# FFN weights in half slabs with a ring of six slots and a load one half slab ahead, in a hybrid decoder layer on 8 cores

**Profile.** The page is one execution under the profiler, slowest core; times in us unless marked ns, Lnnn a source line. Parts: engine busy times, 40 slices in busy tenths (PEclk is TensorE's granted clock), DMA queues, the critical chain, the costliest instruction groups (busy, mean ns, idle before and its releaser), DMA issues.

```text
span 7862.5 us, 70965 instructions; the slowest of 8 cores (7738.7 to 7862.5 us)
## 1 busy us (share of the span) xinstructions
PE 5283.0 (67%) x22432; PEld 2260.3 (29%) x22432; DVE 3447.1 (44%) x7258; ACT 1184.7 (15%) x2708; POOL 893.5 (11%) x622
## 2 busy tenths in 40 slices
PE   0674878778778778443444444678778878887887
PEld 0331323323223223111222222233333333333332
DVE  2333333344444444224333333355556546654555
ACT  0111111111111111112333333000000010001000
POOL 0000111221221221110000000011111101110111
PEclk9766777888888888675556666899889988998998
DMA  4101000000000000000000000857765785667665
GB/s 59 43 33 9 1 1 1 1 1 1 1 1 1 1 1 1 11 10 5 1 1 1 1 1 1 129 97 127 136 112 103 123 150 97 104 121 129 117 106 109
DMA packets 342170, 381.03 MB, mean 48 GB/s; under 512 B 95664, under 2 KB 309040, under 8 KB 335536
## 3 DMA queue, kind: packets, MB, share of 16 engines
q0 software_dynamic: 242496, 323.01, 24.8%
q1 hardware_dynamic: 99312, 53.50, 2.6%
HBM read 682.70 MB, written 16.78 MB: 89 GB/s over the span
## 4 chain that ended last, share of the span: by engine, by line
PE 47%; DVE 22%; DMA 14%; issue 7%; ACT 5%; POOL 2%; SPq 1%; DVEq 1%; ACTq 0%; POOLq 0%
PE psS L268 36%; DMA wb<-w_up 12%; PE psB L268 5%; PE psA L268 4%; DVE MT L290 4%; DVE tg L293 4%; PE psT L271 2%; ACT Pb L281 2%; DVE yacc L290 2%; DVE tg L287 2%; DVE st L842 2%; SPq L260 1%; POOL gtmp L290 1%; DVE yg L290 1%; DVEq L136 1%
## 5 line engine op out<-in xcount | busy, mean ns | idle before, releaser
L268 PE MATMUL psS<-Bst,MT 128*128 128x512 bf16 x5760 | 1597.5, 419 | 194.8 <-DVE MT L290 194.8
L268 PE MATMUL psS<-hn2T,wb 128*128 128x512 bf16 x5632 | 1319.8, 398 | 200.5 <-DMA wb<-w_up 196.0
L299 DVE CAST Bst<-psS 128x512 bf16<-128x512 f32 x640 | 433.9, 690 | 1309.1 <-PE psS L268 1306.6
L268 PEld LDWEIGHTS psS<-Bst,MT 128*128 128x128 bf16 x5760 | 602.9, 105 | 1047.4 <-issue 616.0
L268 PEld LDWEIGHTS psS<-hn2T,wb 128*128 128x128 bf16 x5632 | 569.4, 102 | 943.9 <-issue 343.0
L297 ACT CAST Bst<-psS 128x512 bf16<-128x512 f32 x640 | 374.7, 587 | 1883.1 <-PE psS L268 1883.1
L271 PE MATMUL psT<-ident_b,Pb 128*128 128x128 bf16 x1088 | 146.7, 305 | 633.6 <-ACT Pb L281 597.9
L293 DVE SCALAR_TENSOR_TENSOR tg<-psS,convw,tg 128x511 f32<-128x511 f32 x704 | 527.4, 749 | 76.0 <-DVE tg L287 2.3
L268 PE MATMUL psA<-wb,gb 128*128 128x512 bf16 x1408 | 404.2, 407 | 193.8 <-POOL gb L290 186.3
L287 DVE TENSOR_SCALAR tg<-psS,convw,convb 128x512 f32<-128x512 f32 x352 | 285.1, 810 | 512.1 <-PE psS L268 508.9
L281 ACT ACTIVATE sgt<-tg 128x512 f32<-128x512 f32 x176 | 111.1, 631 | 2232.0 <-DVE tg L293 1655.3
(11 more groups left out here) (228 smaller groups left out, 4734.6 us busy)
## 6 DMA issues: line engine op xcount, KB each, us to landing
wb<-w_up POOLq DMA_DIRECT2D x88, 2048.0 KB, 20.7
wb<-w_down POOLq DMA_DIRECT2D x44, 2048.0 KB, 17.1
wb<-w_out POOLq DMA_DIRECT2D x16, 2048.0 KB, 35.0
xb<-x SPq DMA_DIRECT2D x16, 1024.0 KB, 4.9
hT<-x SPq DMA_DIRECT2D x16, 1024.0 KB, 16.3
out<-hT SPq DMA_DIRECT2D x16, 1024.0 KB, 8.4
w_inS<-w_in POOLq DMA_DIRECT2D x16, 464.0 KB, 27.5
w_gluS<-w_glu POOLq DMA_DIRECT2D x8, 256.0 KB, 9.9
```

The source lines that it names most:

```text
L268: P.add('pe', lambda e: e.matmul(o, lhsT, rhs, start=start, stop=stop), r=r, w=w)
L299: P.add(eng, lambda e: e.tensor_copy(o, in_), r=r, w=w)
```

**Starting point.**

- median of 2 runs: 7875.35 us (7786.09 to 7964.62)
- the profiled execution, its own time: 7864.04 us
- span of its cores: 7738.7 to 7862.5 us
- mean granted TensorE clock, by die: 0.809 and 0.792
- busy share of the span: PE 67%, DVE 44%, ACT 15%, POOL 11%
- weight queue: 323.01 MB, 24.8% of the DMA engines' span
- chain that ended last: PE 47%, DVE 22%, DMA 14%

**Computes.**

```python
def _conv_ffn(h, w_up, conv_w, conv_b, w_down):
    a = h @ w_up                                  # (2048, 2048) @ (2048, 11264)
    a = lax.conv_general_dilated(a, conv_w[:, None, :], window_strides=(1,),
                                 padding=[(CONV_WIDTH - 1, 0)],
                                 dimension_numbers=('NWC', 'WIO', 'NWC'),
                                 feature_group_count=2 * D_FF) + conv_b
    gate, val = jnp.split(a, 2, axis=-1)
    return (jax.nn.silu(gate) * val) @ w_down     # (2048, 5632) @ (5632, 2048)

# in reference():
        h = h + y @ w_out[l]
        h = h + _conv_ffn(_rmsnorm(h, ffn_norm_w[l]), ffn_w_up[l], ffn_conv_w[l],
                          ffn_conv_b[l], ffn_w_down[l])
    return _rmsnorm(h, final_norm_w)
```

**Modification.** A slab now has 256 hidden columns instead of 512, and there are 22 for each group of tokens. Each of the three buffers is seen as two slots of 1 MB, six in all, and three are used for each half slab. The loads of half slab hs + 1 are issued in POOL's order ahead of the work of half slab hs. An output tile of w_down now gets two matmuls instead of four before DVE adds it to hT, and there are 16 such tiles for each half slab. The loads of w_out still take a whole buffer, and now wait for both of its slots.

```diff
--- before.py
+++ after.py
@@ -893,11 +893,13 @@
     sgt = sb("sgt", [128, 512], F32, 200 * KB)
     wbc = [0]
 
+    hwc = [0]
+
     def next_wb(src_ap, view4=False):
         n = wbc[0] % 3
         wbc[0] += 1
-        dst = wbufs[n][:].rearrange("p (a b) c -> p a (b c)", a=4) if view4 else wbufs[n][:]
-        wdma(dst, src_ap, 'wb%d' % n, ('wb', n), r=['phaseD1_done'])
+        P.dma('pool', lambda e: e.dma_start(out=wbufs[n][:], in_=src_ap), 'wo%d' % n, r=['phaseD1_done'],
+              w=[('wb', 2 * n), ('wb', 2 * n + 1)])
         return n
 
     def conv_evac(ps, pk, cidx, G, dst, dkey):
@@ -926,7 +928,7 @@
                 pk, pt = ('A', psA) if j % 2 == 0 else ('B', psB)
                 for k in range(16):
                     src = ysT if k < 8 else ymT
-                    rk = [('wb', n)]
+                    rk = [('wb', 2 * n), ('wb', 2 * n + 1)]
                     rk += [('ysT', k, G)] if k < 8 else [('ymT', k - 8, i)]
                     mm(pt[:], src[:, k % 8, i * 128:(i + 1) * 128], wbufs[n][:, k, :], k == 0, k == 15,
                        rk + ['phaseD1_done'], [pk])
@@ -939,33 +941,51 @@
             transpose_to(hn2_tm, 16, lambda k, j=j: hn2T[:, k, j * 128:(j + 1) * 128], lambda k: fnw[:, k:k + 1],
                          ['hn2_tm'], lambda k, j=j: ('hn2T', k, j))
         h2k = [('hn2T', k, j) for k in range(16) for j in range(4)]
-        for s_ in range(11):
-            ng = next_wb(w_up[:, s_ * 512:(s_ + 1) * 512].rearrange("(k p) n -> p k n", p=128))
-            nv = next_wb(w_up[:, DFF + s_ * 512:DFF + (s_ + 1) * 512].rearrange("(k p) n -> p k n", p=128))
-            nd = next_wb(w_down[s_ * 512:(s_ + 1) * 512, :].rearrange("(f p) n -> p f n", p=128), view4=True)
-            gq = s_ % 2
-            for ft in range(4):
-                f = s_ * 4 + ft
+        def hview(n, kind):
+            flat = wbufs[n // 2][:].rearrange("p k c -> p (k c)")[:, (n % 2) * 4096:(n % 2 + 1) * 4096]
+            if kind == 'up':
+                return flat.rearrange("p (k c) -> p k c", k=16)
+            return flat.rearrange("p (f c) -> p f c", f=2)
+
+        def issue_half(hs):
+            ns = []
+            for kind, src in (('up', w_up[:, hs * 256:(hs + 1) * 256].rearrange("(k p) n -> p k n", p=128)),
+                              ('up', w_up[:, DFF + hs * 256:DFF + (hs + 1) * 256].rearrange("(k p) n -> p k n", p=128)),
+                              ('dn', w_down[hs * 256:(hs + 1) * 256, :].rearrange("(f p) n -> p f n", p=128))):
+                n = hwc[0] % 6
+                hwc[0] += 1
+                wdma(hview(n, kind), src, 'wh%d' % n, ('wb', n), r=['phaseD1_done'])
+                ns.append(n)
+            return ns
+
+        nxt = issue_half(0)
+        for hs in range(22):
+            ng, nv, nd = nxt
+            if hs < 21:
+                nxt = issue_half(hs + 1)
+            gq = hs % 2
+            wgv, wvv, wdv = hview(ng, 'up'), hview(nv, 'up'), hview(nd, 'dn')
+            for ft in range(2):
+                f = hs * 2 + ft
                 cg, cv = 2 * (ft % 2), 2 * (ft % 2) + 1
                 for k in range(16):
-                    mm(SQ(cg), wbufs[ng][:, k, ft * 128:(ft + 1) * 128], hn2T[:, k, :], k == 0, k == 15,
+                    mm(SQ(cg), wgv[:, k, ft * 128:(ft + 1) * 128], hn2T[:, k, :], k == 0, k == 15,
                        [('wb', ng)] + (h2k if k == 0 else []), ['S%d' % cg])
                 for k in range(16):
-                    mm(SQ(cv), wbufs[nv][:, k, ft * 128:(ft + 1) * 128], hn2T[:, k, :], k == 0, k == 15,
+                    mm(SQ(cv), wvv[:, k, ft * 128:(ft + 1) * 128], hn2T[:, k, :], k == 0, k == 15,
                        [('wb', nv)] + (h2k if k == 0 else []), ['S%d' % cv])
                 conv_evac(SQ(cg), 'S%d' % cg, f, G, tg[0], 'tg0')
                 conv_evac(SQ(cv), 'S%d' % cv, 44 + f, G, tg[1], 'tg1')
                 act(sgt[:], tg[0][:], AF.Silu, ['tg0'], ['sgt'])
                 tt('pool', gb[gq][:, ft, :], sgt[:], tg[1][:], ALU.mult, ['sgt', 'tg1'], [('gb', gq, ft)])
-            wd4 = wbufs[nd][:].rearrange("p (a b) c -> p a (b c)", a=4)
             for j in range(4):
                 for dc in range(4):
                     pk, pt = ('A', psA) if dc % 2 == 0 else ('B', psB)
-                    for ft in range(4):
-                        mm(pt[:], gb[gq][:, ft, j * 128:(j + 1) * 128], wd4[:, ft, dc * 512:(dc + 1) * 512],
-                           ft == 0, ft == 3, [('gb', gq, ft), ('wb', nd)], [pk])
-                    hs = hT[:, j, dc * 512:(dc + 1) * 512]
-                    tt('dve', hs, pt[:], hs, ALU.add, [pk, ('h', j)], [('h', j)])
+                    for ft in range(2):
+                        mm(pt[:], gb[gq][:, ft, j * 128:(j + 1) * 128], wdv[:, ft, dc * 512:(dc + 1) * 512],
+                           ft == 0, ft == 1, [('gb', gq, ft), ('wb', nd)], [pk])
+                    hs_ = hT[:, j, dc * 512:(dc + 1) * 512]
+                    tt('dve', hs_, pt[:], hs_, ALU.add, [pk, ('h', j)], [('h', j)])
         for j in range(4):
             i = G * 4 + j
             act(hn2_tm[:], hT[:, j, :], AF.Square, [('h', j)], ['hn2_tm', 'st21'], accum=st[:, 21:22])
```

**Estimate beforehand.** The prediction took a loop between PE and DVE, with a load in it, as the bound; 63 us a slab against 57.4 gave +5.6 us, x44 = +250 us on a base near 7830, so 8080 us, range 7880 to 8290.

**Effect.** The kernel now needs 4.9% more time.

The kernel after takes 1.0493 times the time of before (95% interval 1.0454 to 1.0532). Cores at their usual clock (0.80 to 0.81 as a mean over the run) end at 8129 to 8165 us, where those of before end at 7727 to 7782: some 385 us more. The medians of all runs are 8211.89 us (8153.9 to 8522.46, 11 runs) and 7932.36 us (7772.66 to 7964.62, 10 runs). Both kernels have runs in which one die's cores are granted a lower clock and end later; the comparisons here leave those out, and slab times of before are therefore read from core 0, of the die with the higher clock, and not from core 7.

What follows compares the result with a forecast made beforehand.

Steps and rivals of the forecast that it cites:

- The lookahead removes the load wait: Up part: half a slab of 3 MB loads in about 15 us, asked for nearly half a slab early; PE had waited 196.0 us.
- DVE becomes the limit down: Down part: two matmuls a tile take about 0.45 us, while adds of 692 ns double to 32 a slab.
- the size of the sum: Whole slab: 63 us after against about 57.4 before, so +5.6 us a slab, x44 = +250 us.
- The slab of before: Slab loop before: 2343 matmuls in 700 us and 192 a slab give about 57.4 us.
- The half slab of after: Half slab: 3.3 first gate matmuls + 13.8 evacuations + 1.9 product and handoff + 12.5 adds = 31.5 us.
- may drop the clock and add a few us: Second pause of PE in each slab: the clock may fall there and add a few us.
- The time of 8080 us: Whole kernel after: 8080 us predicted, range 7880 to 8290, with chance 0.70 of being slower.
- its base of 7830 us: Whole kernel before: a time near 7830 us, between the two runs of before, to which +250 us was added.
- The way to the other side: Half slab near 29 us if DVE's adds step by 0.70 us and the clock holds; kernel near 7,860 us, unchanged.

**Why the direction was right and the size too small.**

**The cause.** The time is lost because the change splits the down projection along with the loads. Each output tile of w_down is made of two matmuls instead of four, and DVE adds it to the residual twice as often. With the half-size loads, the ring of six slots and an early issue kept and the down projection done once a slab, the kernel took 7553 us, 0.969 of before; with the split it takes 1.049. Per slab of 512 columns:

| step | us a slab | from |
|---|---|---|
| before | 56.2 | |
| load wait and what follows it, taken away | -6.0 | 50.1 with half loads ahead and the down projection unsplit |
| 16 more adds on DVE | +8.4 | 58.5 with only the adds split, where the wait for weights is nearly gone too |
| second product handoff, pause of PE and start of the up part | +5.8 | the rest, up to the 64.3 of after |

The last step is a remainder of two runs. DVE's timeline of the kernel after shows what is in it: over 40 half slabs the first add starts 2.1 us after the last product, and the first evacuation of the up part 3.4 us after the last add, most of it a wait for PE's first 16 gate matmuls (3.47 us in the chain). A slab now has both twice instead of once, which is 5.5 of the 5.8 us. Two runs bear on it. With the down matmuls freed from the wait for the product, the cores at the usual clock ended some 165 us earlier, 1.9 us for each half slab, so the second wait for the product is worth under 2 us of the 5.8. With adds of half width the slab still took 60.8 us: then PE's slow start behind its pause (0.85 us for two matmuls) and the handoff between the two banks (0.65 us a tile) set the pace. Nothing was run against the 3.4 us at the start of the up part.

**"The lookahead removes the load wait" was right.** PE's idle time before the up matmuls went from 200.5 to 4.5 us. It was worth more than the wait alone. The 180 to 196 us that PE waited for up weights before are 4.1 to 4.5 us a slab, and the whole came to 6.0: the 16 matmuls behind such a wait took 6.55 us, and 16 at full clock take 3.47. How much of it is due to the ring, to the smaller loads or to the early issue wasn't tried apart. The prediction had a half slab's 3 MB load in about 15 us at 207 GB/s. The up loads of 1 MB moved at only 136 to 141 GB/s, which changed nothing, since no slab waits for them.

**"DVE becomes the limit down" was right**, and its price was nearly right: adds of 692 ns step by 0.80 us, and 16 of them made a down part of 12.97 to 13.5 us where 12.5 was put. The Trainium skill, "VectorE: DVE Perf Modes", section on the perf-mode tier table, says that a tensor_tensor with an operand in PSUM runs only in the 1x mode. The trace agrees as far as it goes: 692 ns for 512 columns and about 425 for 256, by which we estimate about 1 ns a column and some 160 ns for each instruction. The Trainium skill, "VectorE: DVE Perf Modes", Rules for kernel authors, says to minimize the count of chained DVE operations. The runs agree: the same sums in twice as many adds cost 8.4 us a slab, though an add hides behind its tile's four matmuls (about 0.95 us) when it comes half as often.

**What failed is the size of the sum.** It put a half slab of after at 31.5 us and a slab of before at 57.4, so +5.6 us a slab and about +250 us; +385 was measured. Three terms were off, each towards a smaller loss, and put right they carry the forecast to about +375; the rest stays open.

- The slab of before was put at 57.4 us, from matmuls counted in 700 us on the slowest core. That window also held a group's end, which has another mix of work, and the core was of the die with the lower clock. The distance of POOL's last products gives 56.2 on a core at the usual clock: 1.2 x 44 = 53 us. The two slabs were also sized by different methods. Added up part by part, as the half slab of after was, the prediction's own figures give 3.3 + 27.6 + 1.9 + 16 x 0.95 + 4.5 (load wait) + 3.3 (slow matmuls behind it) = 55.8 us for before, and so about +317 us.
- The half slab of after was put at 31.5 us and is 32.17: 0.67 x 88 = 59 us. For the 16 adds and the first gate matmuls the sum had 12.5 + 3.3 = 15.8 us, and in two half slabs they took 12.97 + 3.63 = 16.6 and 13.52 + 3.63 = 17.2; 0.5 comes back at the product's handoff (1.40 where 1.9 was put), and the evacuations fit (13.73, put 13.8). Most of the difference is the start of the down part. Behind PE's pause the granted clock was 0.50 from 6950 to 6955 us, and two matmuls with the bank's handoff took 0.92 to 1.01 us, more than DVE's 0.80. The prediction named this as a doubt ("may drop the clock and add a few us") and left it out of the sum.
- The ends of the groups were left out. Where the first w_out buffer still holds the last w_down slot, the w_out load starts 14 us later, and 14 us are lost at one of three such ends.

The time of 8080 us came nearer than the change did, and that is luck: its base of 7830 us lay some 40 us above the runs of before at the usual clock (7773 to 7804), which hid part of the error against the 8154 to 8166 us of after at that clock.

**The way to the other side** (a half slab near 29 us, no change in time) needed adds stepping by 0.70 us and a clock that holds. The adds step by 0.80, and in the trace the clock falls once in each half slab.

**What to carry to other kernels.**

A smaller load need not mean a smaller unit of compute. Loads can be cut and issued ahead while the accumulation in PSUM keeps its length; when the accumulation is cut too, each output tile is evacuated and added once more, and the engine that does so should be priced against the matmuls that are left for one tile (here 0.80 us of add against 0.43 to 0.85 us for two matmuls). To compare two steady loops, measure both from one mark to the same mark on a core at the usual clock; a count in a long window takes in what lies between the loops. A unit of work cut in two also doubles its start and its end: here 2.1 us until the first add and 3.4 us until the first evacuation, once more in each slab.

**What the runs showed of the hardware beyond that.**

The same 323.01 MB cost more DMA time once the up loads came in rows of half the length. Up loads whose rows land as 1 KB moved 205 to 215 GB/s in the trace of before; with rows of 512 B they moved 136 and 141 GB/s in two windows of 5 us of the kernel after, at a DMA share of 1.15 and 1.16 against 1.24 in a down part of before, and the queue's share of the span rose from 24.8% to 30.1%. The Trainium skill, "DMA: Bandwidth & Descriptors", Specifications, gives 512 B as the least transfer for line rate; these loads, which turn float32 into bf16 on the way, are at 512 B on the side of SBUF and well below the rate that rows of 1 KB reach here. In the slabs it cost no time: PE shows no wait for up or down weights there, and the queue moved nothing from 6910 to 6920 us, at the end of a half slab.
